# FFN1's gate and up as seven Strassen products per hidden chunk

## The chip, the cores and the metric

One Trainium2 chip, 8 cores in two dies (cores 0 to 3 and 4 to 7). Every core runs the same program on its own arrangement of the inputs. The metric is the device time of the slowest core in microseconds; the median of three runs counts.

## The reference

A hybrid encoder block for 1024 tokens of width 1024, float32. The part that matters here is its first step:

```
h = rms_norm(x, ffn1_norm_g)
x = x + 0.5 * ((silu(h @ w_gate) * (h @ w_up)) @ w_down)     # 1024 -> 2816 -> 1024
```

Behind it come a combined input projection, a bidirectional state-space mixer and differential attention, cross-attention to a memory of 256 tokens, a second SwiGLU and a final norm.

## The kernel before

Each core computes the whole of FFN1 for all 1024 tokens, as what follows needs all tokens; from the mixer on a core works mostly on its own 128 tokens. X lies in SBUF transposed (feature on partitions, 8 k-tiles of 128 x 1024 tokens). Products in float32 precision are made of three matmuls of a reduced float32 kind: each operand is split into a high part (a ScalarE copy) and the rest (a VectorE subtraction), and high x high, high x rest, rest x high are added in PSUM (lines 856 to 858 for gate/up, 867 to 869 for down, 917 to 919 for the input projection).

The 2816 hidden columns are 22 chunks of 128 (FC), taken as 11 pairs (PAIRS). Per pair TensorE does four units (gate_up: a chunk's gate and up for one half of 512 tokens, 48 matmuls each) and then the down projection (down: 8 output tiles m, 12 matmuls each, 96 in all). The norm's row factor is not applied to X but to the results: VectorE's unit_in multiplies gate and up in PSUM by RB (lines 1287, 1288), ScalarE's unit takes SiLU (477), VectorE multiplies (1294), ScalarE makes the high part of the hidden tile (479), VectorE the rest (1296). Down takes its tiles m = 0 and 1 first, interleaved: 12 matmuls on the first chunk, then the second chunk's first half (waits for hid_lo of unit 2), then its second half (waits for hid_lo of unit 3; the nineteenth matmul). Each finished tile of down is added to X by VectorE (add_down, line 1304). Down uses four pairs of PSUM banks in turn, so TensorE waits for the add of tile m - 4; the gate/up units share those banks.

Weights come by DMA from SP's queue (load, wait for the buffer's release, load) into two buffers each for gate/up (1 MB a chunk) and down, are split by ScalarE (448, 488) and VectorE (1282, 1335), and are used. Each engine runs its instructions in the order written; semaphores are counters that one engine increments and another waits on. PSUM has 8 banks of 512 float32 per partition.

Behind the last down projection VectorE alternates add_down with the split of the new X for the input projection (low_x, line 1265), in which a k-tile is needed before the matmuls that read it; the weight block of the second projection block is split last (1353).

## Time and profile before

| | |
|---|---|
| median of 3 timed runs | 1193.01 us (1192.78 to 1193.4) |
| profiled execution: span of its slowest core (4) | 1226.5 us |
| spans of all cores in it | 1214.1 to 1226.5 us |
| mean granted TensorE clock, die 0 / die 1 | 0.952 / 0.940 |
| busy TensorE / VectorE / ScalarE | 1202.9 / 655.2 / 365.6 us |

The profiled execution has no other time of its own than the spans of its cores; its slowest span is 33.5 us above the median of the timed runs. Busy times are of one core over its span. FFN1 fills the stretch from about 7 to 771 us. A TensorE row's length is that of one matmul through the array; neighbours overlap, so the pace is read from the distance of their starts. Granted clock is the share of full speed that the throttle allowed.

### The profile page before, as it was taken

The page shows a single profiled execution, that of the slowest core. Times are in us where ns is not written, and L with a number is a line of the kernel's source. Part 1 is how long each engine was busy: PE and PEld are TensorE (multiplying, and loading weights), DVE is VectorE, ACT ScalarE, POOL GpSimd, SP SyncE. Part 2 cuts the span into 40 slices and gives each one's busy share as a digit, 9 for nine tenths or more (in the row PEclk, how much of TensorE's full clock was granted, in tenths as well). Part 3 has the DMA queues.
Part 4 walks back from the last instruction along what each step waited for, and adds up shares of the span by engine and source line. Part 5 has one row for each costly group of instructions (what it writes and reads, how often), then busy time and mean ns, then how long its engine had stood idle before and what let it go on. Part 6 is the DMA issues. An engine that isn't in the chain of part 4 may idle for free.

```text
span 1226.5 us, 12754 instructions; the slowest of 8 cores (1214.1 to 1226.5 us)
## 1 busy us (share of the span) xinstructions
PE 1202.9 (98%) x5426; PEld 988.9 (81%) x5426; DVE 655.2 (53%) x747; ACT 365.6 (30%) x465; POOL 63.8 (5%) x32
## 2 busy tenths in 40 slices
PE   7999999999999999999999999999999989989998
PEld 5888888888888888888888888878779969878886
DVE  5653444333443434343434436588755585766876
ACT  5412121120202121121202024313212255656665
POOL 2000000000000000000000002310100210022000
PEclk8899999999999999999999999899999989888889
DMA  9022112011202121020212000413320153989970
GB/s 285 30 81 69 35 27 76 18 52 35 69 35 69 35 64 40 18 86 1 69 35 69 35 1 1 139 39 116 108 65 21 49 172 104 321 286 326 322 270 18
DMA packets 20328, 113.10 MB, mean 92 GB/s; under 512 B 2352, under 2 KB 2608, under 8 KB 10160
## 3 DMA queue, kind: packets, MB, share of 16 engines
q1 hardware_dynamic: 20272, 112.29, 27.9%
q8 instruction: 43, 0.70, 0.2%
q14 instruction: 13, 0.11, 0.0%
HBM read 111.23 MB, written 0.52 MB: 91 GB/s over the span
## 4 chain that ended last, share of the span: by engine, by line
PE 94%; DVE 3%; DMA 1%; POOL 1%; ACT 0%; SPq 0%; issue 0%; DVEq 0%
PE PS L856 13%; PE PS L858 13%; PE PS L857 13%; PE PS L867 7%; PE PS L868 7%; PE PS L869 7%; PE PS L1095 5%; PE PS L1096 5%; PE PS L1097 5%; PE PS L917 3%; PE PS L918 3%; PE PS L919 3%; DMA X<-in_xT 1%; PE PS L926 1%; PE PS L1003 1%; PE PS L1002 1%
## 5 line engine op out<-in xcount | busy, mean ns | idle before, releaser
L856 PE MATMUL PS<-XH,wgu_h 128*128 128x512 f32 x704 | 284.3, 404 | 9.0 <-DVE XL L1265 9.0
L858 PE MATMUL PS<-XH,wgu_l 128*128 128x512 f32 x704 | 283.8, 403 | 0.0
L857 PE MATMUL PS<-XL,wgu_h 128*128 128x512 f32 x704 | 283.7, 403 | 0.0
L856 PEld LDWEIGHTS PS<-XH,wgu_h 128*128 128x128 f32 x704 | 136.6, 194 | 41.3 <-issue 9.4
L477 ACT ACTIVATE tsl<-tg 128x512 f32<-128x512 f32 x44 | 27.8, 632 | 454.3 <-DVE tg L1287 454.3
L858 PEld LDWEIGHTS PS<-XH,wgu_l 128*128 128x128 f32 x704 | 136.4, 194 | 32.1
L857 PEld LDWEIGHTS PS<-XL,wgu_h 128*128 128x128 f32 x704 | 136.6, 194 | 31.7
L1304 DVE SCALAR_TENSOR_TENSOR X<-PS,X 128x1024 f32<-128x1024 f32 x88 | 106.8, 1223 | 102.8 <-PE PS L869 102.8
L867 PE MATMUL PS<-hid_h,wd_h 128*128 128x512 f32 x352 | 141.9, 403 | 0.0
L868 PE MATMUL PS<-hid_l,wd_h 128*128 128x512 f32 x352 | 141.7, 403 | 0.0
L869 PE MATMUL PS<-hid_h,wd_l 128*128 128x512 f32 x352 | 141.7, 403 | 0.0
L1287 DVE TENSOR_TENSOR tg<-PS,RB 128x512 f32<-128x512 f32 x44 | 30.4, 690 | 187.8 <-PE PS L858 187.8
L1282 DVE TENSOR_TENSOR wgu_l<-wgu_raw,wgu_h 128x512 fp32r<-128x512 f32 x88 | 59.7, 689 | 86.8 <-ACT wgu_h L448 86.3
L448 ACT ACTIVATE wgu_h<-wgu_raw 128x512 fp32r<-128x512 f32 x88 | 54.9, 627 | 94.0 <-PE PS L858 89.5
L867 PEld LDWEIGHTS PS<-hid_h,wd_h 128*128 128x128 f32 x352 | 69.3, 197 | 14.9 <-DVE tu L1288 0.4
L868 PEld LDWEIGHTS PS<-hid_l,wd_h 128*128 128x128 f32 x352 | 69.3, 197 | 14.4
L869 PEld LDWEIGHTS PS<-hid_h,wd_l 128*128 128x128 f32 x352 | 69.2, 197 | 14.4
L917 PE MATMUL PS<-XH,wp_h 128*128 128x512 f32 x160 | 65.9, 412 | 0.0
L918 PE MATMUL PS<-XL,wp_h 128*128 128x512 f32 x160 | 65.0, 406 | 0.0
L919 PE MATMUL PS<-XH,wp_l 128*128 128x512 f32 x160 | 65.0, 406 | 0.0
L1296 DVE TENSOR_TENSOR hid_l<-ta,hid_h 128x512 fp32r<-128x512 f32 x44 | 30.5, 693 | 30.7 <-ACT hid_h L479 30.7
L771 POOL COPY ssum<-sq 128x1024 f32<-128x1024 f32 x1 | 1.0, 1039 | 725.3 <-ACT sq L507 725.3
(424 smaller groups left out, 1776.9 us busy)
## 6 DMA issues: line engine op xcount, KB each, us to landing
wgu_raw<-in_wgu SPq DMA_DIRECT2D x21, 1024.0 KB, 4.9
raw_G<-in_w_tail SPq DMA_DIRECT2D x12, 1024.0 KB, 6.6
wd_raw<-in_wd SPq DMA_DIRECT2D x22, 512.0 KB, 5.9
raw_A<-in_w_tail SPq DMA_DIRECT2D x9, 1024.0 KB, 6.7
raw_E<-in_w_tail SPq DMA_DIRECT2D x8, 1024.0 KB, 7.6
raw_F<-in_w_tail SPq DMA_DIRECT2D x8, 1024.0 KB, 9.3
wp_raw<-in_w_in SPq DMA_DIRECT2D x14, 512.0 KB, 4.0
...
```

The lines of the kernel that those rows point to most:

```text
L856: mm(o, wgu_h[:, k, w], XH[:, k, tok], start=k == 0, stop=False)
L857: mm(o, wgu_h[:, k, w], XL[:, k, tok], start=False, stop=False)
L858: last = mm(o, wgu_l[:, k, w], XH[:, k, tok], start=False, stop=k == KT - 1)
L867: mm(o, wd_h[:, c, w], hid_h[:, c, tok], start=c == 0, stop=False)
L868: mm(o, wd_h[:, c, w], hid_l[:, c, tok], start=False, stop=False)
L869: return mm(o, wd_l[:, c, w], hid_h[:, c, tok], start=False, stop=c == 1)
L917: mm(o, wp_h[:, b % 2, k], XH[:, k, tok], start=k == 0, stop=False)
L918: mm(o, wp_h[:, b % 2, k], XL[:, k, tok], start=False, stop=False)
L919: last = mm(o, wp_l[:, b % 2, k], XH[:, k, tok], start=False, stop=k == KT - 1)
L1095: mm(o, left[0], right[0], start=first, stop=False)
L1096: mm(o, left[0], right[1], start=False, stop=False)
L1304: stt(out=X[:, m], in0=halves(down_bank(i, m)), scalar=0.5, in1=X[:, m], op0=ALU.mult, op1=ALU.add).then_inc(x_done, 1)
```

## The change

Pairs 0 and 1 (PLAIN = 2, chunks 0 to 3) are computed as before. For chunks 4 to 21 gate and up of a chunk are a 2 x 2 block product: rows gate and up, columns the two halves of the tokens, inner index the two halves of the 8 k-tiles. It is computed with Strassen's method in Winograd's form: seven products of 4 k-tiles (12 matmuls of 128 x 512 each) instead of eight. The X side needs seven operands, made once: four blocks of normalized X (X times gain times row factor, function normalized, 16 operations of 512 columns put into VectorE's order in pair 0), and the sums t1 and t3 (pair 1), t2 and t4 (beside pair 1's down projection). Their high parts (x_high) and rests (x_low) overwrite XH and XL once the plain units are done. The weight side needs three sums and one difference per chunk (weight_sum, VectorE), and each of the seven operands is split (op_high, op_low) into a ring of four high buffers, the rest in place.

Products accumulate in PSUM banks 0/1 (by chunk), 2 and 3. Between them ScalarE copies intermediate sums out (snap) and VectorE adds the missing product (with_product); SiLU, the product of gate and up, and the split follow. Down has banks 4 to 7 for itself, two pairs in turn, so it waits for the add of tile m - 2. The down projection of a Strassen pair is done inside the next pair, behind product 1 of its first chunk. The rest of the down weights now lies in the raw buffer, so their load waits for the down projection before.

Further edits, without a function of their own here: the gate's SiLU and product are written in place, the DMA scratch is 1024 bytes and tiles start lower in SBUF, two pairs of semaphores of the mixer's end are merged into one pair (mix_normed, mix_tr), and the input projection's first two blocks no longer wait for banks.

The diff, cut to its core and eight columns to the left:

```diff
+PLAIN = 2
+CS = 2 * PLAIN
...
-    wd_l, _ = place("wd_l", [P, 2, D], F32R)
+    (wd_l,), _ = run(Z0, ("wd_l", [P, 2, D], F32R))
     hid_h, _ = place("hid_h", [P, 2, S], F32R)
...
-    return (4, 6, 0, 2)[m % 4] if i < PAIRS - 1 else 2 * (m % 4)
+    return 4 + 2 * (m % 2)
+def product_bank(c, j):
+    return (c % 2, 3, c % 2, 2, c % 2, 2, c % 2)[j]
+def operand(n, rest=False):
+    c, j = CS + n // 7, n % 7
+    if j in (2, 3, 5):
+        return (w_sum_l if rest else w_sum)[:, {3: 0, 2: 1, 5: 2}[j]]
+    k, w = {0: (0, 0), 1: (4, 0), 4: (0, 1), 6: (4, 1)}[j]
+    return (wgu_rest if rest else wgu_raw)[:, c % 2, k:k + 4, w]
...
+    def load_gu(c):
+        if c < CS + 2:
+            sp.wait_ge(gu_lo, 4 * (c - 1))
+        else:
+            sp.wait_ge(unit_done, 2 * CS + 7 * (c - 1 - CS))
         sp.dma_start(wgu_raw[:, c % 2], wgu1[c]).then_inc(s_gu[c % 2], 16)
-        sp.wait_ge(wd_lo, c - 1)
-        sp.dma_start(wd_raw[:, c % 2], wd1[c]).then_inc(s_wd[c % 2], 16)
...
+    def load_wd(i):
+        sp.wait_ge(down_done, KT * i)
+        for c in range(2):
+            sp.dma_start(wd_raw[:, c], wd1[2 * i + c]).then_inc(s_wd[c], 16)
...
+    load_wd(PLAIN)
+    for i in range(PLAIN, PAIRS - 1):
+        load_gu(2 * i + 2)
+        load_gu(2 * i + 3)
+        if i < PAIRS - 1:
+            load_wd(i + 1)
...
+    def wd_high(i, c):
+        act.wait_ge(s_wd[c], 16 * (i + 1))
+        if i:
+            act.wait_ge(down_done, KT * i)
+        nc.scalar.activation(wd_h[:, c], wd_raw[:, c], ACT.Copy).then_inc(wd_hi, 1)
...
+    def op_high(n):
+        c, j = CS + n // 7, n % 7
+        if j in (2, 3, 4, 5):
+            act.wait_ge(sums_done, 4 * (c - CS) + {3: 1, 2: 2, 4: 3, 5: 4}[j])
+        else:
+            act.wait_ge(s_gu[c % 2], 16 * (c // 2 + 1))
+        if n >= 4:
+            act.wait_ge(unit_done, 2 * CS + n - 3)
+        else:
+            act.wait_ge(unit_done, 2 * CS)
+        nc.scalar.activation(op_h[:, n % 4], operand(n), ACT.Copy).then_inc(gu_hi, 1)
+    def x_high(j):
+        act.wait_ge(unit_done, 2 * CS)
+        act.wait_ge(x_ready, (1, 4, 7, 5, 6, 3, 8)[j])
+        nc.scalar.activation(x_ops_h[j][:], x_sum[X_OPS[j]][:], ACT.Copy).then_inc(x_hi, 1)
+    def snap(c, j):
+        n = c - CS
+        act.wait_ge(unit_done, 2 * CS + 7 * n + (1, 3, 4)[j])
+        nc.scalar.activation(of_chunk(c, j)[:], PS[:, product_bank(c, (0, 2, 3)[j])], ACT.Copy).then_inc(tg_done, 1)
+    def gate_silu(c, half):
+        act.wait_ge(unit_free, 2 * CS + 3 * (c - CS) + (1, 3)[half])
+        nc.scalar.activation(of_chunk(c, half)[:], of_chunk(c, half)[:], ACT.Silu).then_inc(silu_done, 1)
+    def hid_high(c, half):
+        act.wait_ge(ta_done, 2 * c + half + 1)
+        nc.scalar.activation(hid_h[:, c % 2, half * HALF:(half + 1) * HALF], of_chunk(c, half)[:], ACT.Copy).then_inc(hid_hi, 1)
+    op_high(0)
+    op_high(1)
+    for j in range(7):
+        x_high(j)
+    for c in range(CS, FC):
+        n = 7 * (c - CS)
+        if c > CS:
+            hid_high(c - 1, 0)
+        op_high(n + 2)
+        if c > CS:
+            hid_high(c - 1, 1)
+        snap(c, 0)
+        op_high(n + 3)
+        if c % 2:
+            wd_high(c // 2, 0)
+        gate_silu(c, 0)
+        op_high(n + 4)
+        if c % 2:
+            wd_high(c // 2, 1)
+        snap(c, 1)
+        op_high(n + 5)
+        snap(c, 2)
+        op_high(n + 6)
+        op_high(n + 7)
+        gate_silu(c, 1)
+        op_high(n + 8)
...
-        if u >= 4 and u % 4 < 2:
-            pe.wait_ge(x_done, KT * (u // 4) - 1 + u % 4)
...
         for m in range(2):
-            if i == PAIRS - 1:
-                pe.wait_ge(unit_free, 4 * i + 3 + m)
+            if i:
+                pe.wait_ge(x_done, KT * i - 1 + m)
             part(m, 0, 0)
...
         for m in range(2, KT):
-            if m >= 4:
-                pe.wait_ge(x_done, i * KT + m - 3)
+            pe.wait_ge(x_done, i * KT + m - 1)
...
+    def product(c, j):
+        n = 7 * (c - CS) + j
+        pe.wait_ge(gu_lo, 4 * CS + n + 1)
+        if c == CS:
+            pe.wait_ge(x_lo, 2 * KT + j + 1)
+        if j == 0:
+            if c >= CS + 2:
+                pe.wait_ge(ta_done, 2 * (c - 2) + 1)
+            else:
+                pe.wait_ge(unit_free, 2 * CS)
+        elif j == 1:
+            if c > CS:
+                pe.wait_ge(unit_free, 2 * CS + 3 * (c - 1 - CS) + 1)
+        elif j == 3:
+            if c > CS:
+                pe.wait_ge(unit_free, 2 * CS + 3 * (c - CS))
+        elif j == 6:
+            pe.wait_ge(unit_free, 2 * CS + 3 * (c - CS) + 2)
+        else:
+            pe.wait_ge(tg_done, 2 * CS + 3 * (c - CS) + {2: 1, 4: 2, 5: 3}[j])
+        on = j in (2, 4, 5, 6)
+        o, h, l = PS[:, product_bank(c, j)], op_h[:, n % 4], operand(n, True)
+        for k in range(4):
+            mm(o, h[:, k], x_ops_h[j][:, k], start=k == 0 and j in (0, 1, 3), stop=False, skip_group_check=on)
+            mm(o, h[:, k], x_ops_l[j][:, k], start=False, stop=False, skip_group_check=on)
+            last = mm(o, l[:, k], x_ops_h[j][:, k], start=False, stop=k == 3, skip_group_check=on)
+        last.then_inc(unit_done, 1)
+    for i in range(PLAIN):
         for u in range(4):
             gate_up(2 * i + u // 2, u % 2)
         down(i)
+    for c in range(CS, FC):
+        for j in range(7):
+            product(c, j)
+            if j == 1 and c % 2 == 0 and c > CS:
+                down(c // 2 - 1)
+    down(PAIRS - 1)
...
-        if b < 2:
-            pe.wait_ge(x_done, KT * (PAIRS - 1) + 5 + b)
-        else:
+        if b >= 2:
...
+    def normalized(name):
+        k0, tok = 4 * (name[1] == "2"), slice((name[2] == "2") * HALF, ((name[2] == "2") + 1) * HALF)
+        for k in range(4):
+            last = stt(out=x_sum[name][:, k], in0=X[:, k0 + k, tok], scalar=par[:, G_FFN1 + k0 + k:G_FFN1 + k0 + k + 1], in1=RB[:, tok],
+                       op0=ALU.mult, op1=ALU.mult)
+        last.then_inc(x_ready, 1)
+    def x_low(j, part):
+        dve.wait_ge(x_hi, 2 * KT + j + 1)
+        k = slice(2 * part, 2 * part + 2)
+        last = tt(x_ops_l[j][:, k], x_sum[X_OPS[j]][:, k], x_ops_h[j][:, k].bitcast(F32), ALU.subtract)
+        if part:
+            last.then_inc(x_lo, 1)
+            dve.wait_ge(s_gu[c % 2], 16 * (c // 2 + 1))
+        if n == 0:
+            dve.wait_ge(unit_done, 2 * CS)
+        elif k != 3:
+            dve.wait_ge(unit_done, 2 * CS + 7 * (n - 1) + {1: 4, 2: 3, 4: 6}[k])
+        if k in (2, 4):
+            dve.wait_ge(sums_done, 4 * n + k // 2)
+        if k == 1:
+            last = tt(w_sum[:, 0], a21, a22, ALU.add)
+        elif k == 2:
+            last = tt(w_sum[:, 1], w_sum[:, 0], a11, ALU.subtract)
+        elif k == 3:
+            last = tt(a21, a11, a21, ALU.subtract)
+        else:
+            last = tt(w_sum[:, 2], a12, w_sum[:, 1], ALU.subtract)
+        last.then_inc(sums_done, 1)
+    def op_low(n):
+        if n < 7 * (FC - CS):
+            dve.wait_ge(gu_hi, 4 * CS + n + 1)
+            tt(operand(n, True), operand(n), op_h[:, n % 4].bitcast(F32), ALU.subtract).then_inc(gu_lo, 1)
+    def with_product(c, n, j, item):
+        dve.wait_ge(unit_done, 2 * CS + 7 * (c - CS) + n)
+        dve.wait_ge(tg_done, 2 * CS + 3 * (c - CS) + (1, 2, 3)[item])
+        t = of_chunk(c, item)
+        tt(t[:], t[:], PS[:, product_bank(c, j)], ALU.add).then_inc(unit_free, 1)
+    def hidden_all(c, half):
+        dve.wait_ge(silu_done, 2 * c + half + 1)
+        t = of_chunk(c, half)
+        if half == 0:
+            dve.wait_ge(unit_done, 2 * CS + 7 * (c - CS) + 7)
+            other = PS[:, product_bank(c, 6)]
+        else:
+            dve.wait_ge(unit_free, 2 * CS + 3 * (c - CS) + 3)
+            other = of_chunk(c, 2)[:]
+        tt(t[:], t[:], other, ALU.mult).then_inc(ta_done, 1)
...
         unit_out(i, 1)
+        if i == 0:
+            normalized("b11")
+            normalized("b12")
+        if i == PLAIN - 1:
+            dve.wait_ge(x_ready, 2)
+            tt(flat4(x_sum["t1"]), flat4(x_sum["b12"]), flat4(x_sum["b11"]), ALU.subtract).then_inc(x_ready, 1)
         unit(i, 2)
+        if i == 0:
+            normalized("b22")
+            normalized("b21")
+        if i == PLAIN - 1:
+            dve.wait_ge(x_ready, 5)
+            tt(flat4(x_sum["t3"]), flat4(x_sum["b22"]), flat4(x_sum["b12"]), ALU.subtract).then_inc(x_ready, 1)
         unit(i, 3)
...
+    for k in (1, 2, 3, 4):
+        weight_sum(CS, k)
+    dve.wait_ge(x_ready, 6)
+    tt(flat4(x_sum["t2"]), flat4(x_sum["b22"]), flat4(x_sum["t1"]), ALU.subtract).then_inc(x_ready, 1)
+    for m in range(KT):
+        add_down(PLAIN - 1, m)
+        if m < 2:
+            if m == 0:
+                dve.wait_ge(x_ready, 7)
+            k = slice(2 * m, 2 * m + 2)
+            last = tt(x_sum["t4"][:, k], x_sum["b21"][:, k], x_sum["t2"][:, k], ALU.subtract)
+            if m == 1:
+                last.then_inc(x_ready, 1)
+                dve.wait_ge(x_ready, 8)
+        else:
+            if m in (2, 4):
+                op_low(m // 2 - 1)
+            x_low((m - 2) // 2, m % 2)
...
+    for c in range(CS, FC):
+        def rest_of(j):
+            if c == CS:
+                for part in range(2):
+                    x_low(j, part)
+        if c > CS:
+            hidden_all(c - 1, 0)
+            hidden_all(c - 1, 1)
+        op_low(n + 2)
+        if c > CS:
+            hid_low(c - 1, 0)
+            hid_low(c - 1, 1)
+        rest_of(3)
+        op_low(n + 3)
+        rest_of(4)
+        if c % 2:
+            wd_low(c // 2, 0)
+        if c % 2 == 0 and c > CS:
+            for m in range(KT):
+                add_down(c // 2 - 1, m)
+        with_product(c, 2, 1, 0)
+        op_low(n + 4)
+        rest_of(5)
+        if c % 2:
+            wd_low(c // 2, 1)
+        op_low(n + 5)
+        rest_of(6)
+        weight_sum(c + 1, 1)
+        weight_sum(c + 1, 2)
+        op_low(n + 6)
+        with_product(c, 5, 4, 2)
+        weight_sum(c + 1, 3)
+        op_low(n + 7)
+        with_product(c, 6, 5, 1)
+        weight_sum(c + 1, 4)
+        op_low(n + 8)
...
```

## Rows read from the trace of the kernel before

**Rows 1.** Profile page, parts 1, 2 and 4: busy time, granted clock in 40 slices, chain.

```profile
PE 1202.9 (98%) x5426; PEld 988.9 (81%) x5426; DVE 655.2 (53%) x747; ACT 365.6 (30%) x465; POOL 63.8 (5%) x32
...
PEclk8899999999999999999999999899999989888889
...
PE 94%; DVE 3%; DMA 1%; POOL 1%; ACT 0%; SPq 0%; issue 0%; DVEq 0%
```

**Rows 2.** Windows: busy us (instructions) of PE, PEld, DVE, ACT, POOL; clock; DMA.

```profile
100.00:746.00 646.00, 646.00 (x2736) 526.57 (x2736) 264.38 (x324) 114.24 (x174) 0.00 (x0) 0.97 0.13 44
```

**Rows 3.** Page, part 5: groups of the whole span; count, busy, mean ns, idle before, releaser.

```profile
L856 PE MATMUL PS<-XH,wgu_h 128*128 128x512 f32 x704 | 284.3, 404 | 9.0 <-DVE XL L1265 9.0
...
L477 ACT ACTIVATE tsl<-tg 128x512 f32<-128x512 f32 x44 | 27.8, 632 | 454.3 <-DVE tg L1287 454.3
...
L1304 DVE SCALAR_TENSOR_TENSOR X<-PS,X 128x1024 f32<-128x1024 f32 x88 | 106.8, 1223 | 102.8 <-PE PS L869 102.8
...
L1282 DVE TENSOR_TENSOR wgu_l<-wgu_raw,wgu_h 128x512 fp32r<-128x512 f32 x88 | 59.7, 689 | 86.8 <-ACT wgu_h L448 86.3
```

**Rows 4.** Timeline of TensorE: start, duration; twelve products apart in gate/up and in down.

```profile
160.00 0.40 PE L857 MATMUL PS<-XL,wgu_h 128*128 128x512 f32 x1
...
162.80 0.40 PE L857 MATMUL PS<-XL,wgu_h 128*128 128x512 f32 x1
...
86.16 0.39 PE L867 MATMUL PS<-hid_h,wd_h 128*128 128x512 f32 x1
...
88.88 0.39 PE L867 MATMUL PS<-hid_h,wd_h 128*128 128x512 f32 x1
```

**Rows 5.** Page, part 6: the gate/up weight transfers; KB each, us to landing.

```profile
wgu_raw<-in_wgu SPq DMA_DIRECT2D x21, 1024.0 KB, 4.9
```

**Rows 6.** Timelines of TensorE and VectorE where the down projection of pair 3 begins.

```profile
270.94 0.39 PE L867 MATMUL PS<-hid_h,wd_h 128*128 128x512 f32 x1
...
276.43 0.39 PE L867 MATMUL PS<-hid_h,wd_h 128*128 128x512 f32 x1
...
273.92 0.69 DVE L1296 TENSOR_TENSOR hid_l<-ta,hid_h 128x512 fp32r<-128x512 f32 x1 [0.70 <-ACT hid_h L479]
...
275.95 2.35 DVE L1304 SCALAR_TENSOR_TENSOR X<-PS,X 128x1024 f32<-128x1024 f32 x2 [0.73 <-PE PS L869]
```

**Rows 7.** Timeline of VectorE: input split, then pair 0 from its third unit on.

```profile
17.19 1.41 DVE L1265 SCALAR_TENSOR_TENSOR XL<-X,par,XH 128x512 fp32r<-128x512 f32 x2
...
61.05 0.69 DVE L1287 TENSOR_TENSOR tg<-PS,RB 128x512 f32<-128x512 f32 x1
...
64.44 1.89 DVE L1282 TENSOR_TENSOR wgu_l<-wgu_raw,wgu_h 128x512 fp32r<-128x512 f32 x3
```

**Rows 8.** Timeline of TensorE in pair 0: first and nineteenth product of its down projection.

```profile
66.79 0.43 PE L867 MATMUL PS<-hid_h,wd_h 128*128 128x512 f32 x1
...
71.52 0.43 PE L867 MATMUL PS<-hid_h,wd_h 128*128 128x512 f32 x1
```

**Rows 9.** Timeline of TensorE after two idle stretches (idle and releaser in brackets).

```profile
14.23 0.47 PE L856 MATMUL PS<-XH,wgu_h 128*128 128x512 f32 x1 [1.84 <-DVE XL L1265]
...
15.50 0.63 PE L858 MATMUL PS<-XH,wgu_l 128*128 128x512 f32 x1
...
18.88 0.40 PE L857 MATMUL PS<-XL,wgu_h 128*128 128x512 f32 x1
...
1101.49 0.76 PE L1095 MATMUL PS<-high_D,oT_h 128*128 128x512 f32 x1 [3.00 <-DVE oT_l L1737]
...
1107.88 0.40 PE L1095 MATMUL PS<-high_C,oT_h 128*128 128x512 f32 x1
```

**Rows 10.** Timelines of VectorE and TensorE around the end of the last down projection.

```profile
762.70 2.28 DVE L1265 SCALAR_TENSOR_TENSOR XL<-X,par,XH 128x1024 fp32r<-128x1024 f32 x1
...
779.86 3.40 DVE L1353 TENSOR_TENSOR wp_l<-wp_raw,wp_h 128x1024 fp32r<-128x1024 f32 x1
...
771.17 0.43 PE L917 MATMUL PS<-XH,wp_h 128*128 128x512 f32 x1
```

More of the change, by code:

```diff
@@ L134, in build @@
     wgu_l, o_gl = place("wgu_l", [P, KT, 2, P], F32R)
+    (wgu_rest,), _ = run(W0, ("wgu_rest", [P, 2, KT, 2, P], F32R))
+    (op_h,), _ = run(o_gh, ("op_h", [P, 4, 4, P], F32R))
+    (w_sum,), _ = run(o_gl, ("w_sum", [P, 3, 4, P], F32))
+    (w_sum_l,), _ = run(o_gl, ("w_sum_l", [P, 3, 4, P], F32R))
     wd_raw, Z0 = place("wd_raw", [P, 2, D], F32)
     wd_h, _ = place("wd_h", [P, 2, D], F32R)
-    wd_l, _ = place("wd_l", [P, 2, D], F32R)
+    (wd_l,), _ = run(Z0, ("wd_l", [P, 2, D], F32R))
     hid_h, _ = place("hid_h", [P, 2, S], F32R)
-    hid_l, _ = place("hid_l", [P, 2, S], F32R)
-    T0 = at[0]
-    tg, _ = place("tg", [P, 2, HALF], F32)
-    tsl, _ = place("tsl", [P, 2, HALF], F32)
-    tu, _ = place("tu", [P, 2, HALF], F32)
-    ta, _ = place("ta", [P, 2, HALF], F32)
-    sq, _ = place("sq", [P, 2, S], F32, T0)
-    ssum, _ = place("ssum", [P, S], F32, T0 + 2 * S * 4)
+    hid_l, E0 = place("hid_l", [P, 2, S], F32R)
+    E0 = E0 + 2 * S * 4
+    BUF = 4 * HALF * 4
+    T0 = Z0 + 40960
+    (sq, ssum), _ = run(T0, ("sq", [P, 2, S], F32), ("ssum", [P, S], F32))
     G0 = nc.sbuf_usable_end // 32 * 32 - 2 * PIECE * 4
     (sq_pool,), _ = run(G0, ("sq_pool", [P, 2, S], F32))
-    assert at[0] <= nc.sbuf_usable_end
+    (tg, tu), _ = run(E0 + 5 * BUF, ("tg", [P, 2, HALF], F32), ("tu", [P, 2, HALF], F32))
+    b11, b12, b21, b22, t1, t2 = (E0 + n * BUF for n in range(6))
+    t4 = XL0
+    x_sum = {k: run(o, (f"x_{k}", [P, 4, HALF], F32))[0][0] for k, o in (
+        ("b11", b11), ("b12", b12), ("b21", b21), ("b22", b22), ("t1", t1), ("t2", t2), ("t3", b12), ("t4", t4))}
+    X_OPS = ("b11", "b21", "t2", "t1", "t3", "b22", "t4")
+    x_ops_l = [run(o, (f"xl{n}", [P, 4, HALF], F32R))[0][0] for n, o in enumerate((b11, b21, t2, t1, b12, b22, t4))]
+    x_ops_h = [run(o, (f"xh{n}", [P, 4, HALF], F32R))[0][0] for n, o in enumerate([XH0 + n * BUF for n in range(4)] + [XL0 + n * BUF for n in (1, 2, 3)])]
+    U0 = E0 + 6 * BUF
+    u_tmp = [run(o, (f"u{n}", [P, HALF], F32))[0][0] for n, o in enumerate((U0, U0 + 2048, U0 + 4096, RB0, RB0 + 2048))]
+    assert U0 + 6144 <= nc.sbuf_usable_end
     wp_raw, _ = place("wp_raw", [P, 2, KT, P], F32, W0)
@@ L258, in build @@
             "xs_tr", "g_done", "xs_used", "g_used", "xsn_done", "yo_done", "yd_done"))
[L259 removed]
+        y_read, y_gated, mix_normed, mix_tr = (sem(n) for n in ("y_read", "y_gated", "mix_normed", "mix_tr"))
         lam_sum, lam_exp = sem("lam_sum"), sem("lam_exp")
@@ L501, in _ @@
+            for half in range(2):
+                hid_high(FC - 1, half)
+            act.wait_ge(unit_done, 2 * CS + 7 * (FC - CS))
             high_weights(0)
@@ L895, in down @@
                     last.then_inc(down_done, 1)
-            for i in range(PAIRS):
+            def product(c, j):
[3 more added lines that the diff above has]
+                    pe.wait_ge(x_lo, 2 * KT + j + 1)
+                if j == 0:
+                    if c >= CS + 2:
+                        pe.wait_ge(ta_done, 2 * (c - 2) + 1)
+                    else:
+                        pe.wait_ge(unit_free, 2 * CS)
+                elif j == 1:
+                    if c > CS:
[14 more added lines that the diff above has]
+                last.then_inc(unit_done, 1)
+            for i in range(PLAIN):
                 for u in range(4):
@@ L1327, in _, with wd_low @@
             root(0)
-            for i in range(PAIRS):
+            def wd_low(i, c):
+                dve.wait_ge(wd_hi, 2 * i + c + 1)
+                tt(wd_l[:, c], wd_raw[:, c], wd_h[:, c].bitcast(F32), ALU.subtract).then_inc(wd_lo, 1)
+            def normalized(name):
[4 more added lines that the diff above has]
+                last.then_inc(x_ready, 1)
@@ L1329, in _, with hid_low @@
+            def hid_low(c, half):
+                dve.wait_ge(hid_hi, 2 * c + half + 1)
+                tok = slice(half * HALF, (half + 1) * HALF)
+                tt(hid_l[:, c % 2, tok], of_chunk(c, half)[:], hid_h[:, c % 2, tok].bitcast(F32), ALU.subtract).then_inc(hid_lo, 1)
+            for i in range(PLAIN):
                 unit_in(i, 0)
@@ L1348, in _ @@
                         add_down(i, m)
+            for k in (1, 2, 3, 4):
[12 more added lines that the diff above has]
+                        dve.wait_ge(x_ready, 8)
+                else:
+                    if m in (2, 4):
+                        op_low(m // 2 - 1)
+                    x_low((m - 2) // 2, m % 2)
+            for c in range(CS, FC):
+                n = 7 * (c - CS)
+                def rest_of(j):
[33 more added lines that the diff above has]
+                op_low(n + 8)
+            for half in range(2):
+                hidden_all(FC - 1, half)
+            for half in range(2):
+                hid_low(FC - 1, half)
             def split_weights(b):
```

82 lines of the change are left out of this document (48 added, 34 removed).

## The prediction

> **What bounds the kernel now.** I read the page first. TensorE is busy for 98% of the span, VectorE for 53%, ScalarE for 30%, and the chain that ended last lies on TensorE for 94% [rows 1]. So a stage gets shorter only if TensorE executes fewer products or idles less. Then I took FFN1 by itself as a window: from 100 to 746 us TensorE holds 2736 matmuls in 646.0 us and never idles, while VectorE works 264 us and ScalarE 114 us [rows 2]. The groups say what the helpers wait for: the 704 matmuls of line 856 have hardly any idle time before them, while ScalarE's SiLU and VectorE's adds wait for TensorE [rows 3]. One matmul thus costs 646.0 / 2736 = 0.236 us; its mean length in the groups, 404 ns [rows 3], overlaps with the next one and must not be used. At full clock it is 2.80 / 12 = 0.233 us in gate/up and 2.72 / 12 = 0.227 us in the down projection [rows 4].
>
> **What is removed.** A chunk of 128 hidden columns takes 2 x 2 x 8 x 3 = 96 gate/up matmuls now and 7 x 4 x 3 = 84 after. Eighteen of 22 chunks change: 18 x 12 = 216 matmuls of the same shape, 216 x 0.236 = **51.0 us** off the path. If the new products ran at the down projection's pace, 1512 x 0.0067 = 10 us more would go; I keep the gate/up pace, whose X operands they resemble, and 10 us as a bound.
>
> **Does the helper work fit?** A chunk of seven products lasts 84 x 0.236 = 19.8 us. VectorE gets per chunk 18 operations of 512 columns (7 rests, 4 weight sums, 3 additions of a product, 2 hidden products, 2 hidden rests) at 0.69 us [rows 3], 12.4 us, and per pair two weight rests and eight adds of 1.22 us, 12.2 us, the adds beside the down projection's 21.8 us. ScalarE gets 14 operations at 0.63 us [rows 3], 8.8 us. Both fit, so only order can hurt. I walked an odd chunk with time 0 at its first product and 2.8 us per product. ScalarE: hidden high part 0 at 0.7, operand 2, hidden high part 1 until 2.6, snap 0 until 3.5, operand 3, a weight copy until 5.2, SiLU behind VectorE's addition until 7.6, operand 4, a weight copy until 9.2, snap 1 until 9.9, operand 5, snap 2 until 11.9. VectorE ends the rests of operands 2 to 6 at 2.7, 4.8, 8.9, 11.2 and 13.2; TensorE wants them at 5.6, 8.4, 11.2, 14.0 and 16.8. Snap 1 is wanted at 11.2: 1.3 us of room, the tightest. Product 6 needs the addition after product 4, 14.7 against 16.8. Transfers of gate/up weights are issued as the chunk before ends and land in 4.9 us [rows 5]; the first weight sum reads them at 11.2. In an even chunk the down projection stands between products 1 and 2 with its adds in VectorE's queue; the chain behind it (add 1.2, addition 0.7, SiLU 0.6, operand 0.6, rest 0.7) ends 4 us after it and is wanted after 5.6. I cost the steady chunks at nothing; without that room each microsecond is paid 18 times.
>
> **Two banks instead of four for down.** Output tile m now waits for the add of tile m-2, which stands behind the wait on TensorE with all later products. In pair 3 the projection begins at 270.94, tile 2 at 276.43, and the add of tile 0 begins at 275.95 [rows 6]. It takes 1.22 [rows 3], so tile 2 could start at 277.17 plus about 0.15 for the handover (an estimate; 0.05 to 0.4): 0.9 us late. Tile 3 needs the second add at 278.4 and would start at 280: no wait. Nine pairs (0 and 2 to 9) pay it: **8.1 us**, from 7 to 11.
>
> **Pair 0.** Sixteen 512-column operations that normalize X enter VectorE's queue, eight ahead of unit 2 and eight between unit 2's rest and unit 3. The same operation with SBUF operands takes 1.41 us for two [rows 7], 5.5 us for eight when nothing disturbs it. Now unit 2 starts at 61.05 and is through at 64.44, 3.4 us; three weight rests follow, 1.9 [rows 7]. After: 61.05 + 5.5 + 3.4 + 1.9 + 5.5 + 3.4 = 80.75. The down projection's nineteenth matmul waits for exactly that last rest, and starts at 71.52 now, with the first at 66.79 [rows 8]. It would start at 80.9: **9.4 us** of stall, which contains the 1 us that bank 4 is read late. Nothing later takes it back, as TensorE is the bound again at once.
>
> **The change-over.** Call D the first down matmul of pair 1. VectorE leaves unit 3 at D + 3.6 (273.92 + 0.61 against 270.94 [rows 6]). Then come four weight sums (2.6), the 2048-column t2 (2.4, twice a 1024-column one) and only then the add of tile 0: done at D + 9.8 where tile 2 was due at D + 5.5. Stall **4.5 us**. Afterwards VectorE has 5 adds and 9 input halves or rests in the rest of the projection and keeps ahead by 1 us or more of each tile; seven ScalarE copies of at most 2.5 us (four times 0.63) are also in time. In the first chunk the halves of products 3 to 6 remain, 8 x 1.2 us, in front of rests and additions: by the same walk products 4 to 6 wait **0.9 us** together (0 to 4).
>
> **The clock after a long idle.** After 1.84 us of idle at 14.23 the matmuls run on at full length until 15.50 and then at 0.43 us apart until 18.88; after 3.00 us at 1101.49 the half level, 1.2 GHz, holds until 1107.88 [rows 9]. The second case is 14 matmuls at 0.427 instead of 0.227 us, 2.8 us. The stalls of 9.4 and 4.5 us are longer than either, so I add **2 x 2.8 = 5.6 us** (0 to 7). For stalls of 0.9 us I add nothing.
>
> **The end of FFN1.** In the last pair VectorE interleaves adds with splits of the new X that take 2.28 us [rows 10]; tile 5, 6 and 7 now wait for its adds and the projection ends about 1.2 us later. TensorE finishes it at 771.17, but the second weight block is ready only at 779.86 + 3.40 = 783.26, just before use [rows 10], so about **1.2 us** (0 to 2) shows.
>
> **Sum.** 51.0 - 8.1 - 9.4 - 4.5 - 0.9 - 5.6 - 1.2 = 21.3 us. Against the profiled execution that is 1226.5 to 1205.2 us of span. That execution is 33.5 us above the median of the timed runs; the terms are VectorE latencies and matmul counts, which do not scale much with it (216 at 0.233 is 50.4), so I take the same 21.3 off the median: 1193.0 - 21.3 = **1171.7 us**.
>
> **Rivals.** (a) Slower: the clock falls at the short stalls too. That 0.9 us is short beside 1.84 us speaks against it; for it speaks that the fall at 15.50 came after matmuls had resumed [rows 9]. At 2.8 us each, nine pairs cost 25 us: 1197 us; it decides from 21.3 / 9 = 2.4 us per stall. The Trainium skill ("TensorE: Matmul & The Clock Gate", "A second HAM failure mode: psum-queue depth-cycling") says that brief idles between groups that cycle through PSUM banks can make the clock swing between its levels; by that rule this rival holds.
> (b) The helper chains run over by about 1 us per chunk, at snap 1 or behind the down projection: 18 us, 1190 us; the room of 1.3 us and idle VectorE time speak against it.
> (c) The products run at the faster pace: 10 us, 1162 us. Nothing tells why down is faster [rows 4], and the new operands lie elsewhere.
> (d) The change does not bring what it says, because the stall of pair 0 is smaller: VectorE's normalizing would have to run in less than 5.5 us per eight. Or the clock stays up: 5.6 us, 1166 us.
>
> **Chances.** Forecast, sizes off by a few us: 0.62; (a) 0.08, half of it above the old time; (b) 0.12, a third above; (c) 0.10; (d) 0.08. Within 0.2%, 2.4 us, is what a measurement here cannot tell from no change. Faster 0.89, same 0.02, slower 0.09. The range runs from (c) with (d), 1156, to (b) with 2 us over, 1192.
>
> **What would show it.** TensorE with 216 fewer matmuls; one idle stretch near 9 us in pair 0, released by VectorE's hidden rest; one near 4.5 us in pair 1 and nine near 0.9 us, released by the adds; no waits of products for rests or snaps after the first Strassen chunk; 0.43 us spacing only behind the two long ones. Waits inside every chunk, or half-rate stretches in every pair, would make the prediction wrong.

## The result, and the profile after

| | median | runs | ratio to the kernel before, 95% interval |
|---|---|---|---|
| kernel before, beside it | 1193.2 us | 4 | |
| changed kernel, first comparison | 1183.8 us | 4 | 0.9885 [0.984, 0.993] |
| changed kernel, second comparison | 1167.3 us | 6 | 0.9775 [0.9762, 0.9788] |
| forecast | 1171.7 us, 1156 to 1192 | | 0.982 |

The kernel became faster. The ratios compare fast executions alone, in which neither die is slowed as a whole, while the medians take in all executions. By the ratio the first comparison gives 14 us (the medians lie 9 us apart), the second 27 us (26 by the medians). The first comparison cannot be read without the list of its cores: in its profiled execution, on record with 1181.5 us, two cores of eight ran their late stages at a granted clock of 0.92, and in its other executions other cores did. Its profile has three parts that answer to [rows 1] and [rows 3] (busy us, share and instructions of an engine; granted clock in 40 slices; the chain; groups with count, busy us, mean ns, idle before and releaser).

```profile
PE 1131.3 (96%) x5210; PEld 925.6 (78%) x5210; DVE 757.3 (64%) x890; ACT 428.9 (36%) x580; POOL 63.3 (5%) x32
...
PEclk8989989999999999999999999999999988888899
...
PE 86%; DVE 9%; DMA 1%; ACT 1%; issue 1%; POOL 1%; SPq 1%; DVEq 0%; ACTq 0%
...
L1043 PE MATMUL PS<-xh,op_h 128*128 128x512 f32 x504 | 198.3, 393 | 1.9 <-DVE u L1536 1.9
...
L1458 DVE SCALAR_TENSOR_TENSOR X<-PS,X 128x1024 f32<-128x1024 f32 x88 | 106.9, 1222 | 137.3 <-PE PS L990 137.2
L988 PE MATMUL PS<-hid_h,wd_h 128*128 128x512 f32 x352 | 140.8, 400 | 21.2 <-DVE X L1458 11.3
```

There are 5210 matmuls instead of 5426, the 216 of the prediction. TensorE is busy for 96% instead of 98%, VectorE for 64% instead of 53%, and the chain now has 9% on VectorE. The down projection's first product (L988) has 21.2 us of idle time before it, where the gate/up products (L1043) have 1.9. In the PEclk row six of the last eight slices stand at 8. The spans of the cores say that only some of them have this:

```profile
core 1: 1159.2 us, clock 0.987
...
core 3: 1179.7 us, clock 0.959
```

Cores 2 and 3 need 1177.7 and 1179.7 us at a mean clock of 0.96, the other six 1159.2 to 1164.2 at 0.984 to 0.987. The kernel before has such pairs of cores as well: five of the 17 executions timed beside e_order took 1207 to 1209 us, with one pair at a clock of 0.97. By windows core 3 has the clock of the others until 740 us (here core 3; busy us and count of PE, PEld, DVE, ACT, POOL, then clock and DMA share):

```profile
100.00:740.00 640.00, 626.78 (x2709) 508.66 (x2708) 389.14 (x475) 198.74 (x311) 18.23 (x8) 0.99 0.14 48
740.00:1160.00 420.00, 413.02 (x2129) 344.41 (x2128) 292.20 (x324) 188.99 (x211) 37.94 (x18) 0.92 0.49 169
```

### The profile page after: what moved, and what is told of

Read it like the earlier page. It is cut to its first block, busy times and chain, and to the rows that moved or that the text cites. A ratio compares the mean times of both kernels' runs of the same rounds, so it can differ in the third digit from the quotient of the medians.

```text
span 1179.7 us, 12896 instructions; the slowest of 8 cores (1159.2 to 1179.7 us)
## 1 busy us (share of the span) xinstructions
PE 1131.3 (96%) x5210; PEld 925.6 (78%) x5210; DVE 757.3 (64%) x890; ACT 428.9 (36%) x580; POOL 63.3 (5%) x32
## 4 chain that ended last, share of the span: by engine, by line
PE 86%; DVE 9%; DMA 1%; ACT 1%; issue 1%; POOL 1%; SPq 1%; DVEq 0%; ACTq 0%
PE PS L1043 9%; PE PS L1045 9%; PE PS L1044 9%; PE PS L988 6%; PE PS L989 6%; PE PS L990 6%; PE PS L1249 5%; PE PS L1250 5%; PE PS L1251 5%; PE PS L1070 3%; PE PS L1072 3%; PE PS L1071 3%; DVE X L1458 2%; DMA X<-in_xT 1%; PE PS L977 1%; PE PS L979 1%
## 5 line engine op out<-in xcount | busy, mean ns | idle before, releaser
L1043 PE MATMUL PS<-xh,op_h 128*128 128x512 f32 x504 | 198.3, 393 | 1.9 <-DVE u L1536 1.9
L1044 PE MATMUL PS<-xl,op_h 128*128 128x512 f32 x504 | 196.3, 389 | 0.0
L988 PE MATMUL PS<-hid_h,wd_h 128*128 128x512 f32 x352 | 140.8, 400 | 21.2 <-DVE X L1458 11.3
L1045 PE MATMUL PS<-xh,wgu_rest 128*128 128x512 f32 x288 | 113.0, 392 | 0.0
L1043 PEld LDWEIGHTS PS<-xh,op_h 128*128 128x128 f32 x504 | 94.7, 188 | 22.8 <-DVE wgu_rest L1530 2.3
L1044 PEld LDWEIGHTS PS<-xl,op_h 128*128 128x128 f32 x504 | 94.7, 188 | 20.9
L988 PEld LDWEIGHTS PS<-hid_h,wd_h 128*128 128x128 f32 x352 | 67.1, 191 | 42.1 <-DVE X L1458 17.5
L1045 PE MATMUL PS<-xh,w_sum_l 128*128 128x512 f32 x216 | 84.5, 391 | 0.0
L1530 DVE TENSOR_TENSOR wgu_rest<-wgu_raw,op_h 128x512 fp32r<-128x512 f32 x72 | 49.6, 688 | 33.9 <-ACT op_h L567 33.9
L977 PE MATMUL PS<-XH,wgu_h 128*128 128x512 f32 x128 | 53.5, 418 | 11.0 <-DVE XL L1419 10.4
L1045 PEld LDWEIGHTS PS<-xh,wgu_rest 128*128 128x128 f32 x288 | 53.9, 187 | 12.6
L1072 PE MATMUL PS<-XH,wp_l 128*128 128x512 f32 x160 | 63.2, 395 | 0.0
L978 PE MATMUL PS<-XL,wgu_h 128*128 128x512 f32 x128 | 52.6, 411 | 0.0
```

Of the source, the lines that this page charges most:

```text
L977: mm(o, wgu_h[:, k, w], XH[:, k, tok], start=k == 0, stop=False)
L988: mm(o, wd_h[:, c, w], hid_h[:, c, tok], start=c == 0, stop=False)
L1043: mm(o, h[:, k], x_ops_h[j][:, k], start=k == 0 and j in (0, 1, 3), stop=False, skip_group_check=on)
L1044: mm(o, h[:, k], x_ops_l[j][:, k], start=False, stop=False, skip_group_check=on)
L1045: last = mm(o, l[:, k], x_ops_h[j][:, k], start=False, stop=k == 3, skip_group_check=on)
L1072: last = mm(o, wp_l[:, b % 2, k], XH[:, k, tok], start=False, stop=k == KT - 1)
```

## Experiments

Two theories stood after this result. **A**: the sum of the prediction holds in FFN1, and the first comparison is disturbed behind it, where two cores lose some 17 us. **B**: FFN1 gained less, or a stage behind it gives a part back. The diffs below are shortened: loops and waits are partly in words, and `...` marks a cut.

**b_again, a_again: both kernels once more, unchanged, on one chip.**

> The kernel before, profiled and timed against itself, for a trace at the same granted clock as that of the changed kernel (0.96 against 0.99 in FFN1 so far). Theory A, the sum of the prediction holds and the clock hid it: the last down projection ends some 25 us later than the changed kernel's 731.2 us, so at 756 to 758 us, and the stages behind it last as long as there (431 us on undisturbed cores). Theory B, the change also made the later stages slower by the 8 us that are missing in the timed ratio: the later stages last 423 us here. Ratio 1.000 in both.

> The changed kernel again, for a ratio from more runs. Theory A: ratio near 0.982 (21 us), as the sum says; theory B: 0.9885 as measured first (13.7 us), with the stages behind FFN1 longer than in the kernel before at the same clock.

Measured: 1193.15 us (ratio 0.9999 [0.9991, 1.0008]) and 1167.29 us (0.9775 [0.9762, 0.9788]). The cores of each are alike, 1182.2 to 1190.2 us and 1160.1 to 1165.1; the slowest of both is core 5:

```profile
core 5: 1190.2 us, clock 0.992
```

```profile
core 5: 1165.1 us, clock 0.984
```

So both kernels can now be compared at full clock, core 5 with core 5, stage by stage (from the starts of TensorE's instructions; a step is the distance from the start of one matmul to the start of the next; in us, with the number of matmuls in brackets):

| stretch | before | changed | difference |
|---|---|---|---|
| end of pair 0's last gate/up unit | at 66.95 | at 68.68 | +1.7 |
| gate/up of one pair, nine pairs | 44.79 (192) | 38.57 (168) | 9 x -6.22 = -56.0 |
| pair 0: idle ahead of down, and down | 21.78 | 1.68 + 32.72 | +12.6 |
| pair 1's down (the change-over) | 21.78 | 28.46 | +6.7 |
| first Strassen pair, beyond its pace | 0 | 2.3 | +2.3 |
| down, pairs 2 to 9 | 21.78 | 22.75 | 8 x 0.97 = +7.8 |
| last down | 22.08 | 25.16 | +3.1 |
| input projection, its first 60 matmuls | 17.09 | 13.99 | -3.1 |
| from there to the end of the kernel | 418.4 | 418.2 | -0.2 |

The rows from gate/up to the projection sum to -26.6 us; with the first and the last it is -25.1, the difference of the two spans. On the core that sets the time theory A holds and B falls: the stages behind take the same time. On the others a part does come back: the last row is 414.1 to 418.4 us over the cores of the kernel before and 418.1 to 418.6 in the changed one; why is open. The first row is no effect of the order: two kernels below with the same code up to there have that point at 66.82 and 68.18, and within one execution it varies from core to core, from 63.2 to 67.0 before and from 64.0 to 68.7 in the changed kernel.

The new pace shows in the 168 product matmuls of one pair, which take 38.58 us here (0.2296 us each):

```profile
306.78 0.40 PE L1043 MATMUL PS<-xh,op_h 128*128 128x512 f32 x1
...
345.36 0.40 PE L988 MATMUL PS<-hid_h,wd_h 128*128 128x512 f32 x1
```

The idle stretches on TensorE in the changed kernel behind pair 0's gate/up and ahead of the last down, and what follows them (start, duration, line and operation; in brackets the idle time before and its releaser):

```profile
70.36 0.47 PE L988 MATMUL PS<-hid_h,wd_h 128*128 128x512 f32 x1 [1.68 <-DVE tu L1442]
...
82.94 0.80 PE L988 MATMUL PS<-hid_h,wd_h 128*128 128x512 f32 x1 [8.24 <-DVE hid_l L1450]
83.53 0.63 PE L989 MATMUL PS<-hid_l,wd_h 128*128 128x512 f32 x1
...
87.63 0.40 PE L989 MATMUL PS<-hid_l,wd_h 128*128 128x512 f32 x1
...
157.55 0.79 PE L988 MATMUL PS<-hid_h,wd_h 128*128 128x512 f32 x1 [4.05 <-DVE X L1458]
...
162.71 0.40 PE L988 MATMUL PS<-hid_h,wd_h 128*128 128x512 f32 x1
...
195.04 0.47 PE L1043 MATMUL PS<-xh,op_h 128*128 128x512 f32 x1 [1.92 <-DVE u L1536]
...
228.97 0.50 PE L988 MATMUL PS<-hid_h,wd_h 128*128 128x512 f32 x1 [0.64 <-DVE X L1458]
229.31 0.40 PE L989 MATMUL PS<-hid_l,wd_h 128*128 128x512 f32 x1
229.55 0.40 PE L990 MATMUL PS<-hid_h,wd_l 128*128 128x512 f32 x1
```

8.24 us in pair 0, released by VectorE's hidden rest; 4.05 us in pair 1, released by an add; 1.92 us before product 6 of the first Strassen chunk; and 0.64 us where tile 2 waits for the add of tile 0, once in each of eight pairs. VectorE's queue shows the first two:

```profile
74.12 5.38 DVE L1490 SCALAR_TENSOR_TENSOR x_b<-X,par,RB 128x512 f32<-128x512 f32 x8
79.42 0.68 DVE L1441 TENSOR_TENSOR tg<-PS,RB 128x512 f32<-128x512 f32 x1
...
82.19 0.69 DVE L1450 TENSOR_TENSOR hid_l<-tg,hid_h 128x512 fp32r<-128x512 f32 x1 [0.69 <-ACT hid_h L532]
...
150.86 0.69 DVE L1450 TENSOR_TENSOR hid_l<-tg,hid_h 128x512 fp32r<-128x512 f32 x1 [0.70 <-ACT hid_h L532]
...
154.07 2.28 DVE L1591 TENSOR_TENSOR x_t<-x_b,x_t 128x2048 f32<-128x2048 f32 x1
156.28 1.22 DVE L1458 SCALAR_TENSOR_TENSOR X<-PS,X 128x1024 f32<-128x1024 f32 x1
```

Eight normalizations, 5.38 us together, stand ahead of unit 3's first operation (its gate times the row factor) at 79.42, and the 2048-column t2 of 2.28 us ahead of the add at 156.28.

**e_tiles: tiles 0 and 1 of down, one after the other in pairs 2 to 9**, so that tile 0 is whole sooner and its add is done when tile 2 wants the bank.

```diff
-for m in range(2): part(m, 0, 0), part(m, 0, 1)
-wait hid_lo 4i+3: part(0,1,0), part(1,1,0); wait 4i+4: part(0,1,1), part(1,1,1)
+wait hid_lo 4i+4
+for m in range(2):
+    pe.wait_ge(x_done, KT * i - 1 + m)
+    part(m, 0, 0), part(m, 0, 1), part(m, 1, 0), part(m, 1, 1).then_inc(down_done, 1)
```

> Pairs 2 to 9: down's tiles 0 and 1 are made one after the other instead of interleaved, so the first tile is complete twelve matmuls before tile 2 is due instead of three. Theory (VectorE's add of tile 0 is the wait): the eight idle stretches of 0.64 us (about 0.9 us of delay each) vanish, FFN1 ends 7 us earlier. Rival (the wait is a fixed cost of resuming behind any semaphore, or the pause gives the clock relief that is lost again): under 2 us.

Measured: 1160.21 us, 0.9714 [0.970, 0.9728]. From the end of pair 0's last gate/up unit to the end of FFN1 it takes 656.9 us instead of 664.3, on the slowest core of each: 7.4 us less. By the medians over the eight cores it is 656.0 instead of 664.6, 8.5 us less. Down takes 21.80 us in these pairs, without idle time, as the first add now starts 3.0 us behind the start of down (222.07) instead of 5.0 (222.69). First the changed kernel, then e_tiles:

```profile
227.69 2.36 DVE L1458 SCALAR_TENSOR_TENSOR X<-PS,X 128x1024 f32<-128x1024 f32 x2 [5.70 <-PE PS L990]
```

```profile
225.03 1.22 DVE L1467 SCALAR_TENSOR_TENSOR X<-PS,X 128x1024 f32<-128x1024 f32 x1 [3.66 <-PE PS L990]
227.75 1.23 DVE L1467 SCALAR_TENSOR_TENSOR X<-PS,X 128x1024 f32<-128x1024 f32 x1 [1.50 <-PE PS L990]
```

Two adds back to back became two adds a tile apart. The wait needed both, the two pairs of banks and the interleaved first tiles: with four pairs of banks the kernel before has none, and with two a change of the order alone removes it.

**e_norm: the sixteen normalizations of b22 and b21 go in between pair 0's adds**, out of the way of units 2 and 3.

```diff
 unit(i, 2)
-split_gu(2 * i + 2, range(3)); normalized("b22"); normalized("b21")
...
+split_gu(2 * i + 2)
 for m in range(KT):
     add_down(i, m)
+    if m < 4: normalized("b22" if m < 2 else "b21", two of its four k)
```

> Eight of the sixteen normalizing operations of pair 0 (blocks b22 and b21) move from ahead of unit 3 into the gaps between the adds of tiles 0 to 3, and three weight rests move behind unit 3. Theory (VectorE's order makes the stall): the idle stretch of 8.2 us falls to under 2.5 us and the half-rate stretch behind it (8 matmuls, 1.6 us) goes, some 7 us in all. Rival (VectorE's work is the bound in pair 0 in whatever order): the stall only moves to the tiles of down, under 3 us gained.

Measured: 1161.87 us, 0.9734 [0.9721, 0.9747]; FFN1 4.8 us shorter.

```profile
68.50 0.47 PE L988 MATMUL PS<-hid_h,wd_h 128*128 128x512 f32 x1 [1.68 <-DVE tu L1442]
...
74.07 0.50 PE L988 MATMUL PS<-hid_h,wd_h 128*128 128x512 f32 x1 [1.23 <-DVE hid_l L1450]
...
77.61 0.50 PE L988 MATMUL PS<-hid_h,wd_h 128*128 128x512 f32 x1 [1.89 <-DVE X L1458]
...
78.91 0.63 PE L990 MATMUL PS<-hid_h,wd_l 128*128 128x512 f32 x1
```

The stall of 8.24 us became 1.23 and 1.89, so the queue position was its cause. The half-rate stretch was expected to go and stayed on this core, behind the third of three short idle stretches, and on three more; on the other four cores none follows, and pair 0's down takes 25.6 instead of 27.2 us. By the medians over the cores FFN1 is 6.0 us shorter.

**e_order: at the change-over the adds go ahead of t2 and the input halves.**

```diff
-weight_sum 1..4; t2; add 0; t4 half; add 1; t4 half; add 2; x_low; add 3 ... with op_low and x_low between
+weight_sum 1, 2; add 0; weight_sum 3, 4; add 1; t2; add 2; t4 half; add 3; t4 half; add 4; op_low 0; x_low 0; add 5 ... with op_low and x_low between
```

> The change-over alone: the adds of pair 1's tiles go ahead of weight sums 3 and 4, t2 and t4, so none of VectorE's operations is dropped, only their order changes. Theory (VectorE has more work between the last plain unit and the first Strassen chunk than TensorE, so it is the bound there): the idle stretch of 4.05 us and its half-rate stretch go, but products of the first Strassen chunk wait 3 to 5 us more; the FFN1 end moves by under 3 us. Rival (the order is at fault, as in pair 0): 6 to 8 us gained.

Measured: FFN1 only 1.4 us shorter on the slowest core, 2.7 by the medians over the cores (1176.39 us, 0.980 [0.9737, 0.9863], with pairs of cores at a clock of 0.96 to 0.97 in most executions; the profiled one, without them, 1165.55). The 4.05 us are gone, but waits come back later:

```profile
154.05 0.50 PE L988 MATMUL PS<-hid_h,wd_h 128*128 128x512 f32 x1 [0.65 <-DVE X L1458]
...
184.05 0.50 PE L1043 MATMUL PS<-xh,op_h 128*128 128x512 f32 x1 [1.74 <-DVE wgu_rest L1530]
...
191.89 0.47 PE L1043 MATMUL PS<-xh,op_h 128*128 128x512 f32 x1 [1.92 <-DVE u L1536]
```

0.65 us at the change-over, then 1.74 us on a weight rest and 1.92 us on a sum: 4.3 us of idle time where there were 6.0. From 148 to 192 us VectorE is busy for 41.7 of 44.0 us, so it has hardly any room; order moves most of the wait and removes little.

**e_all: the three edits together.**

> Down's tiles 0 and 1 one after the other in pairs 2 to 9, b22 and b21 moved into the adds of pair 0, and the adds first in the change-over. Theory: the gains of the first two (7.1 and 5.4 us) add up, and the third gives 0 to 3: 1152 to 1155 us, ratio 0.966 to 0.968. Rival (shorter stalls are paid back by a lower granted clock, as VectorE and TensorE work more densely): 1158 us or more.

Measured: 1155.72 us, 0.9649 [0.9588, 0.971], 1148.2 to 1152.0 where all cores have one clock; FFN1 14.7 us shorter, against 7.4 + 4.8 + 1.4 = 13.6, and by the medians over the cores 16.6 against 8.5 + 6.0 + 2.7 = 17.2. The edits add up.

**e_extra: an eighth product in every Strassen chunk.** It repeats product 6's twelve matmuls into a free bank, and nothing uses its result.

```diff
+if j == 6:
+    e = PS[:, 3]
+    for k in range(4):
+        mm(e, h[:, k], x_ops_h[j][:, k]); mm(e, h[:, k], x_ops_l[j][:, k]); mm(e, l[:, k], x_ops_h[j][:, k])
```

> The changed kernel with an eighth product of 12 matmuls per Strassen chunk, whose result is not used (repeats product 6's operands into bank 3), so a chunk has 96 matmuls as before the change. Theory (TensorE's count is what is paid): 216 x 0.2296 = 49.6 us slower than the changed kernel, about 1217 us, ratio 1.020, which is the price of all that was added. Rival (VectorE or ScalarE sets part of a chunk): the extra product fills waits and costs under 40 us.

Measured: 1217.69 us, 1.0161 [1.0094, 1.0228]; FFN1 49.6 us longer, 216 x 0.2296. The count of matmuls is priced one to one, at the products' own pace. At this pace 192 matmuls take 44.12 us, where the old order takes 44.79: 56.0 us is 50.4 for the 216 removed (at 0.233) and 5.6 for 1512 that run 0.0037 us sooner each. What makes one product faster than another was still open; the next three runs are about it.

**b_banks: the kernel before, each unit's 24 matmuls of one bank in a row** instead of a change of bank every three.

```diff
-for k in range(KT): for w in range(2): three products into bank w
+for w in range(2): for k in range(KT): three products into bank w
```

> The kernel before with gate and up of a unit made one after the other from chunk 2 on: 24 matmuls in a row into one PSUM bank instead of alternating every three. For the pace of the new products, 0.2296 us against 0.2333 in gate/up. Theory B (matmuls that stay in one bank run closer): pace 0.2296, 1920 x 0.0037 = 7 us faster. Theory L (it is where the X operands lie, XH and XL, since the input projection from the same tiles has 0.233 too): pace stays at 0.2333, within 1 us.

Measured: 1200.8 us, 1.0023 [0.9971, 1.0076]; 192 matmuls take 44.79 us at full clock, as before. How often the bank changes is not the reason.

```profile
312.81 0.39 PE L851 MATMUL PS<-XH,wgu_h 128*128 128x512 f32 x1
...
315.62 0.39 PE L851 MATMUL PS<-XH,wgu_h 128*128 128x512 f32 x1
```

**b_align, b_misalign: the kernel before with tiles moved in SBUF.** By byte address in a partition, X, XH and XL (X split into XH and XL, the moving operands) lie 128 beyond a multiple of 256, the gate/up weights (the stationary operands) and both operands of the down projection at a multiple. b_align puts XH and XL at a multiple too; b_misalign leaves them and puts the weights 128 beyond.

```diff
-at = [16512]          # b_align alone
+at = [16640]
...
+at[0] = -(-at[0] // 256) * 256          # b_align
+at[0] = -(-at[0] // 256) * 256 + 128    # b_misalign
 W0 = at[0]
```

> The kernel before with every tile from X on placed 128 bytes higher, padded so that the weight and hidden tiles keep their place modulo 256. X, XH and XL then begin at a multiple of 256 bytes per partition, as the hidden tiles do, instead of 128 beyond one. Theory (the place of the X operands costs the 0.0067 us per matmul): the pace of gate/up falls from 0.2333 to 0.2267, FFN1 shortens by 2112 x 0.0067 = 14 us and the input projection with it, about 1177 us. Rival (gate/up is slower for another reason, as its weight tiles or their number): pace 0.2333, no change.

> The kernel before with the tiles from wgu_raw on (weights, hidden) placed 128 bytes beyond a multiple of 256, XH and XL as they were. Theory (place modulo 256): the down projection slows from 0.2267 to 0.2333 as well, 1056 x 0.0067 = 7 us. Rival (only the relation of weight and moving operand counts): gate/up gets faster or stays, down changes by another amount.

Measured: 1184.47 us (0.9821 [0.9744, 0.9897]; 1174.9 to 1175.9 where all cores have one clock) and 1176.34 us (0.9825 [0.9748, 0.9901]). Twelve matmuls apart, the two in turn:

```profile
302.75 0.39 PE L857 MATMUL PS<-XH,wgu_h 128*128 128x512 f32 x1
...
305.47 0.39 PE L857 MATMUL PS<-XH,wgu_h 128*128 128x512 f32 x1
```

```profile
302.71 0.39 PE L858 MATMUL PS<-XL,wgu_h 128*128 128x512 f32 x1
...
305.43 0.39 PE L858 MATMUL PS<-XL,wgu_h 128*128 128x512 f32 x1
```

Both give 2.72 us, the down projection's step of [rows 4], where gate/up had 2.80. Down itself stays at 21.76 us per 96 in b_misalign, where 7 us more were expected. Moving either operand does the same, so it is not that one of them lies at a multiple of 256, but that both lie alike. In 600 us without idle time the count of matmuls on core 5 says it once more, first b_again, then b_misalign (columns as in [rows 2]; a few records can be missing):

```profile
100.00:700.00 600.00, 600.00 (x2598) 487.27 (x2597) 252.20 (x308) 106.15 (x163) 0.00 (x0) 1.00 0.13 48
```

```profile
100.00:700.00 600.00, 600.00 (x2649) 496.82 (x2648) 258.98 (x318) 111.73 (x171) 0.00 (x0) 1.00 0.14 48
```

Seventeen microseconds of 1193 were there to be had without any change of the algorithm.

**a_align, e_align: the changed kernel, and e_all, with XH and XL at a multiple of 256.**

```diff
-at = [-(-nc.sbuf_base // 32) * 32]
+at = [-(-nc.sbuf_base // 256) * 256]
...
+at[0] = -(-at[0] // 256) * 256
 W0 = at[0]
```

> The changed kernel with X, XH and XL at a multiple of 256 bytes, nothing else, for what the change is worth between two kernels that are both placed so (b_align: about 1175.5 us). Theory: 384 plain and 480 projection matmuls gain 0.0067 us each, 126 products 0.03 us each, less 1 to 2 us that the stall of pair 0 grows by, as VectorE's chain there stays where it is: about 1159 us, ratio 0.971. The change is then worth 16 to 17 us, not 26, since its products no longer run faster than what they replace. Rival (alignment and change are independent): 1167 - 17 = 1150 us.

> The version with the three reorderings, and X, XH, XL at a multiple of 256 bytes. Theory: the plain units (384 matmuls) and the input projection (480) at 0.2267 and the products at 0.2267 plus their 0.03 us at each switch, together some 864 x 0.0067 + 126 x 0.02 = 8 us less than without: near 1144 us, ratio 0.958. Rival: as without, 0.965.

Measured: a_align 1162.23 us, 0.9716 [0.9669, 0.9763], 1157.9 to 1158.5 where all cores have one clock. Products take 38.08 us per pair, 0.2267 a matmul, down's own pace. Against b_align's 1174.9 to 1175.9 the change is worth some 17.6 us between kernels that are placed alike, not 26: nine pairs of gate/up now gain 43.52 - 38.08 = 5.4 us each, 49.0 together, 7.0 less than the 56.0 above. e_align: 1153.71 us, 0.9636 [0.9572, 0.970], the lowest median of all. Its core spans show more than the time does:

```profile
core 2: 1149.6 us, clock 0.967
...
core 5: 1134.1 us, clock 0.989
```

Six cores end at 1134 to 1138 us, against 1142.8 to 1150.1 in e_all; cores 2 and 3 end at 1149 to 1150 at a clock of 0.97. The 1144 us that were expected are missed: in each of the seven executions at least one pair of cores has such a clock, as in five of the eleven of the kernel before that were timed beside it. Whether TensorE's denser work makes this more frequent is open.

## Why the prediction came out as it did

The direction and the mechanism held, and most terms. One term was clearly mis-sized, and one wait was forecast that a cover held back.

**What is removed** (51.0 forecast, 56.0 measured): this is the term that was off. The count was right; the pace was not. The prediction kept the gate/up pace for the new products, "whose X operands they resemble". They ran at 0.2296 us instead of 0.2333, and with XH and XL moved by less than 256 bytes (a_align) at 0.2267: the place of the operands sets it. Rival (c) named this and gave 0.10 to it with 10 us; 5.6 us came. It had also taken 0.236 from a window at clock 0.97 [rows 2], so 51.0 is 0.6 above 216 x 0.2333. The prediction wrote "Nothing tells why down is faster"; the addresses in the code would have told of a difference to weigh.

**Two banks for down** (8.1 forecast, 7.8 measured): 0.97 us, not 0.9, but in eight pairs, so the sum is nearer than its parts. In pair 0 TensorE runs at half rate there and the add is in time. The handover took 0.06 us and not 0.15 (the add of tile 0 begins at 227.69 and takes 1.22, tile 2 starts at 228.97), and the first matmul behind the wait is a long one. That the place of the first add is what matters is shown by e_tiles.

**Pair 0** (9.4 forecast, 1.68 + 8.24 = 9.9 measured) and its half rate (2.8 forecast; about ten matmuls 0.43 instead of 0.23 us apart, 2.0): 12.2 against 12.6 together. Rival (d) falls.

**The change-over** (4.5 and 2.8 forecast; 4.05 idle, 6.7 with its half rate) **and the first chunk** (0.9 forecast, 2.3 measured): 8.2 against 9.0 together. (The working read 0.61 us for the hidden rest, where [rows 6] has 0.69; that is 0.1 us. It also had ScalarE's SiLU wait for TensorE, where [rows 3] names VectorE as releaser; nothing hangs on it.) The walk through the first chunk gave product 6 too little lateness, 1.92 us being its one wait; the 2.3 lies within the 0 to 4 set for it.

**The end of FFN1** (1.2 forecast, 0 measured): the last down grew by 3.1 us, more than forecast, and the projection shrank by 3.1. The later end of down was covered by waits that the projection had anyway. The prediction let 1.2 us through a cover that held all of it; the kernel before:

```profile
768.94 0.50 PE L917 MATMUL PS<-XH,wp_h 128*128 128x512 f32 x1 [1.47 <-DVE wp_l L1353]
...
771.82 1.84 PE L826 MATMUL PS<-cst,ssum 128*128 128x1 f32 x16
```

The projection has an idle stretch of 1.47 us there, on the second weight block, and one of 1.12 us on XL before it. In the changed kernel it has none, so the weight block does not hold it any more.

**Steady chunks** (nothing forecast, nothing measured): TensorE waits for no rest and no snap from the second Strassen pair on; rival (b) falls.

**The clock at short stalls** (rival (a)): the 0.64 us stretch at 228.97 is followed by matmuls 0.34, 0.24 and 0.24 us apart, at full rate, in each of the eight pairs and on all eight cores; rival (a) falls. A window from 240 to 612 us holds six of them (372.00 less 368.18 busy is six times 0.64) and has a granted clock of 1.00. The section "A second HAM failure mode: psum-queue depth-cycling" of the Trainium skill's "TensorE: Matmul & The Clock Gate" has the clock swing where TensorE idles briefly and often between groups that cycle through PSUM banks. At 0.64 us of idle time once in 61 us this trace shows no swing, the granted clock being 1.00.

```profile
240.00:612.00 372.00, 368.18 (x1603) 300.23 (x1602) 215.31 (x278) 104.30 (x180) 0.00 (x0) 1.00 0.15 51
```

Summed, 21.3 us were forecast and 26.6 read from the two traces up to the projection (25.1 between the spans, 26 timed): 5.0 more from the products and 1.2 from the end, less 0.9, as the stalls with their half rate took 29.4 instead of 28.5. The first comparison's 14 us is smaller by what pairs of cores lost at the lower clock. That the forecast of 1171.7 lies within 5 us of the 1167.3 is thus in part luck: the products' pace came from placement, which the prediction had left aside, and between kernels placed alike the change brings 17.6 us, less than forecast.
